# A mixture-of-experts decoder step: the sum transposes of an expert ahead of the down product of the expert before it

## The chip, the cores and the metric

The kernel runs on one core of a Trainium2 chip, from one launch. The metric is the device time of an execution in microseconds. Three executions of the kernel before took 1028.06, 1028.51 and 1025.3 us; the median is 1028.06 us.

## What is computed

One layer of a hybrid decoder for 520 tokens, 512 of a prompt and 8 of a sample batch, all in float32. A joint input projection feeds a recurrent branch and a sliding-window attention branch; both are projected back, gated and summed, and a LayerNorm follows. Behind it stands the part that this case is about, a mixture of 32 experts of which each token uses two:

```python
def expert_block(args):
    xi, e = args
    h = jax.nn.silu(xi @ w_gate[e]) * (xi @ w_up[e])
    return h @ w_down[e]
...
y = layer_norm(ALPHA * x1 + ff, ln2_g, ln2_b)
```

`w_gate` and `w_up` are 1024 x 512 for each expert and `w_down` is 512 x 1024, so an expert has three matrices of 2 MB in float32.

## The kernel before

The first half (to about 496 us of the profile) is the projections, the recurrence, the attention and the first LayerNorm. The router then builds tables that give each expert a block of up to 64 token rows. Each block is held as 128 half rows of 512 values in `xg`, so that both halves of a row lie on different partitions.

The expert stage runs over 32 experts. Each engine has its own instruction list, and the order within a list is the order in the code: there is no planner. For expert e:

- SyncE streams the weights through a ring of 11 slots of 2 MB (`load`, L497, with the transfers at L508 and L511). The order is `CHUNKS` (L130): the two halves of gate and up of expert e, then the down matrix of expert e-1. A load waits until the chunk 11 places before it has been read (`read_by`, L427): by the first half of a gate/up product, the second half, or a down product. The last down matrix comes in two halves (L559).
- GpSimd gathers the rows (`gather`, L715, transfer at L705; four buffers) and scatters the results (`scatter`, L724, transfer at L711). The gather of expert e+4 waits until the scatter of expert e has landed.
- TensorE (`expert`, L1136) does the gate/up product (`gate_up`, L1092, lines L1105 and L1106) in two halves that each wait for their weights, transposes the next expert's rows (`block_t`, L1080, line L1089), does the down product of the expert before (`down`, L1120, line L1132) and transposes the gate/up sums (`gate_up_t`, L1109, line L1117). The sums have to be copied out by ScalarE first. The last down product waits for its second half of weights halfway through.
- ScalarE (`expert`, L1395) copies the gate/up sums to SBUF (L1382), scales the residual rows (L1387) and takes the sigmoid of the transposed gate (L1393).
- VectorE (`expert`, L1959) copies the transposed rows (L1940), scales the down product's result and adds it to the rows (`out_rows`, L1942, line L1947), forms the hidden values with two multiplies (`hidden`, L1950, lines L1953 and L1957) and applies the LayerNorm's factors to the rows of expert e+2 (`scale_xg`, L1928).

The gate/up sums use three PSUM banks in turn, the down products three others, the row transposes bank 0, and the sum transposes bank 4. After the last expert SyncE waits for the last two scatters and reads the expert results back, and VectorE and ScalarE do the second LayerNorm.

Of the kernel before, what the change touches and what calls it, by code (L numbers as in the profile page):

```python
# [144 lines left out]
def build(nc, A, O):  # L145
    ctx = ExitStack()
    with ctx:
# [618 lines left out]
        def _(pe):  # L766
# [313 lines left out]
            def block_t(e):  # L1080

                pe.wait_ge(s_xs, 2 * e + 2)
                if e:
                    pe.wait_ge(s_xte, e)
                transpose_x(xg[e % NXG], s_xtp)

            def transpose_x(src, signal):
                for q in range(4):
                    last = nc.tensor.transpose(bank[0][:, q * P:(q + 1) * P], src[:, q:512:4], ident[:, :])  # L1089
                last.then_inc(signal, 1)  # L1090

            def gate_up(e):  # L1092
                pe.wait_ge(s_xte, e + 1)
                if e >= 3:
                    pe.wait_ge(s_gue, e - 2)
                for half, signal in enumerate((s_guh, s_gup)):
                    pe.wait_ge(*landed(e, half))
                    product_gu(bank[1 + e % 3], xt[e % 2], slot[place(e, half)], half).then_inc(signal, 1)
# [10 lines left out]
            def gate_up_t(e):  # L1109
                pe.wait_ge(s_gue, e + 1)  # L1110
                if e:
                    pe.wait_ge(s_hh, e)
                transpose_gu(gu[e % 2], s_gt)

            def transpose_gu(src, signal):
                for q in range(4):
                    last = nc.tensor.transpose(bank[4][:, q * P:(q + 1) * P], src[:, q:512:4], ident[:, :])  # L1117
                last.then_inc(signal, 1)

            def down(e):  # L1120
                pe.wait_ge(s_hh, e + 1)
                pe.wait_ge(*landed(e, 2))
                if e >= 3:
                    pe.wait_ge(s_ye, e - 2)
                product_down(bank[5 + e % 3], hT[e % 2], slot[place(e, 2)], s_yp, e == NE - 1)
# [10 lines left out]
            def expert(e):  # L1136
                gate_up(e)
                if e + 1 < NE:
                    block_t(e + 1)
                if e:  # L1140
                    down(e - 1)
                gate_up_t(e)

            block_t(0)
            for e in range(NE):
                expert(e)
                if e == 2:
                    pe.wait_ge(s_tabo, 1)
                    n_over = pe.value_load(ovT[0:1, NOV:NOV + 1], min_val=0, max_val=NOV)
# [288 lines left out]
        def _(dve):  # L1438
# [489 lines left out]
            def scale_xg(e):  # L1928

                x = xg[e % NXG][:, :]  # L1930
                dve.wait_ge(s_g[e % NXG], 16 * (e // NXG + 1))
                v.tensor_tensor(x, x, g1[:, :], ALU.mult).then_inc(s_xs, 1)  # L1932
                dve.wait_ge(s_xs, 2 * e + 1)
                v.tensor_tensor(x, x, b1[:, :], ALU.add).then_inc(s_xs, 1)

            def copy_xt(e):
                dve.wait_ge(s_xtp, e + 1)
                if e >= 2:
                    dve.wait_ge(s_gup, e - 1)
                v.tensor_copy(xt[e % 2][:, :], bank[0]).then_inc(s_xte, 1)  # L1940

            def out_rows(e):  # L1942

                x = xg[e % NXG][:, :]
                dve.wait_ge(s_fl, e + 1)
                dve.wait_ge(s_yp, e + 1)
                v.scalar_tensor_tensor(out=x, in0=bank[5 + e % 3], scalar=tabW[:, e:e + 1], in1=x,  # L1947
                                       op0=ALU.mult, op1=ALU.add).then_inc(s_ye, 1)

            def hidden(e):  # L1950

                dve.wait_ge(s_sgm, e + 1)
                v.tensor_tensor(sgm[e % 2][:, :, :], sgm[e % 2][:, :, :], t4[:, :, 0:CAP], ALU.mult).then_inc(s_h1, 1)  # L1953
                dve.wait_ge(s_h1, e + 1)
                if e >= 2:
                    dve.wait_ge(s_yp, e - 1)
                v.tensor_tensor(hT[e % 2][:, :, :], sgm[e % 2][:, :, :], t4[:, :, CAP:P], ALU.mult).then_inc(s_hh, 1)  # L1957

            def expert(e):  # L1959
                if e + 1 < NE:  # L1960
                    copy_xt(e + 1)
                if e:
                    out_rows(e - 1)
                hidden(e)
                if e + 2 < NE:
                    scale_xg(e + 2)

# [5 lines left out]
            for e in range(NE):  # L1973
                expert(e)
                if e == 2:
                    dve.wait_ge(s_tabo, 1)
                    n_over = dve.value_load(ovT[0:1, NOV:NOV + 1], min_val=0, max_val=NOV)
# [77 lines left out]
```

## Time and profile before

| | before |
|---|---|
| median of three runs | 1028.06 us |
| lowest and highest run | 1025.3 and 1028.51 us |
| span of the profiled execution | 1022.4 us |
| TensorE busy | 886.7 us (87%) |
| VectorE busy | 447.2 us (44%) |
| ScalarE busy | 284.0 us (28%) |
| GpSimd busy | 116.7 us (11%) |
| bytes moved | 263.16 MB, mean 257 GB/s |

The span goes from the first to the last instruction of the profiled execution. No other time of that execution is recorded; the median of the runs is 5.66 us longer than its span. The page cuts the span into 40 slices of 25.6 us and gives one digit per slice. Busy shares are means over stages with different limits, so the rows further down are read stage by stage. A matmul of this kernel in the expert stage has 64 columns of the array, and two of them run side by side (L1105 with L1106). In the chain and the timeline "SPq" is the transfer-issuing queue of SyncE, "PEld" the weight load of TensorE.

### The profile page before, as it was taken

What the parts mean: (1) busy time and instruction counts of PE and PEld (TensorE: products, weight loads), DVE (VectorE), ACT (ScalarE), POOL (GpSimd) and SP (SyncE); (2) the same over time, 40 slices, a digit from 0 to 9 for tenths busy, and PEclk for the clock granted to TensorE, in tenths of its full rate; (3) what the DMA queues carried; (4) which work ended last, traced back from release to release, by engine and by line L of the source; (5) the groups of instructions that cost most, each with busy time, mean ns of one, the idle gap of its engine ahead of it and who ended that gap; (6) DMA issues with size and microseconds to landing.
All of it is one profiled execution on the core that took longest, in us unless ns stands there. A gap on an engine that the chain in (4) does not pass through costs nothing.

```text
span 1022.4 us, 14534 instructions
## 1 busy us (share of the span) xinstructions
PE 886.7 (87%) x5897; PEld 615.2 (60%) x5897; DVE 447.2 (44%) x916; ACT 284.0 (28%) x540; POOL 116.7 (11%) x200
## 2 busy tenths in 40 slices
PE   7999999989999999999449999997787877777870
PEld 7899999888999999999433333332232322322330
DVE  5765867775656544533632223322222212222217
ACT  4766544444354422211402111111010110110123
POOL 1000300000000010030220121121111111111110
PEclk9999999989999999999759999999999999999995
DMA  8434522112212423259679999999999999999946
GB/s 236 164 84 83 181 84 75 52 42 83 83 42 83 82 85 90 83 201 377 254 277 391 422 422 419 421 419 422 422 421 422 422 421 423 421 422 421 422 174 247
DMA packets 86101, 263.16 MB, mean 257 GB/s; under 512 B 28783, under 2 KB 59659, under 8 KB 65394
## 3 DMA queue, kind: packets, MB, share of 16 engines
q1 hardware_dynamic: 78994, 246.94, 62.3%
q0 software_dynamic: 7040, 15.28, 4.0%
q8 instruction: 47, 0.77, 0.3%
q14 instruction: 20, 0.16, 0.1%
HBM read 257.36 MB, written 15.16 MB: 267 GB/s over the span
## 4 chain that ended last, share of the span: by engine, by line
PE 47%; SPq 26%; DMA 11%; DVE 8%; issue 4%; ACT 3%; POOL 0%; DVEq 0%; POOLq 0%; ACTq 0%
PE ps L803 32%; SPq L508 22%; SPq L511 4%; DMA xg<-x_half,idG 4%; PE ps L1105 3%; PE ps L1132 3%; DMA ff_half<-xg,idD 3%; DMA slot<-in_w_up 3%; PE ps L924 1%; PE ps L934 1%; PE ps L900 1%; DVE hL L1542 1%; DMA raw<-in_w_in 1%; PE ps L851 1%; PE ps L778 1%
## 5 line engine op out<-in xcount | busy, mean ns | idle before, releaser
L1105 PE MATMUL ps<-slot,xt 128*64 128x512 f32 x512 | 232.0, 600 | 48.8 <-DMA slot<-in_w_up 48.0
L1106 PE MATMUL ps<-slot,xt 128*64 128x512 f32 x512 | 232.6, 601 | 0.0
L1105 PEld LDWEIGHTS ps<-slot,xt 128*64 128x64 f32 x512 | 66.4, 138 | 185.8 <-issue 140.2
L803 PE MATMUL ps<-xTh,wh 128*128 128x260 f32 x688 | 143.2, 289 | 0.0
L803 PE MATMUL ps<-xTl,wh 128*128 128x260 f32 x688 | 139.7, 285 | 0.0
L803 PE MATMUL ps<-xTh,rawL 128*128 128x260 f32 x688 | 139.6, 285 | 0.0
L1132 PE MATMUL ps<-slot,hT 128*64 128x512 f32 x512 | 116.9, 597 | 18.4 <-issue 17.0
L1461 DVE TENSOR_TENSOR rawL<-raw,wh 128x1024 fp32r<-128x1024 f32 x68 | 84.1, 1241 | 67.1 <-ACT wh L1190 67.0
L803 PEld LDWEIGHTS ps<-xTh,wh 128*128 128x128 f32 x688 | 107.2, 191 | 7.1 <-issue 6.3
L803 PEld LDWEIGHTS ps<-xTl,wh 128*128 128x128 f32 x688 | 107.3, 191 | 0.0
L803 PEld LDWEIGHTS ps<-xTh,rawL 128*128 128x128 f32 x688 | 107.3, 191 | 0.0
L1382 ACT ACTIVATE gu<-ps 128x512 f32<-128x512 f32 x32 | 19.1, 597 | 292.3 <-PE ps L1106 292.3
L1940 DVE COPY xt<-ps 128x512 f32<-128x512 f32 x32 | 22.1, 691 | 154.4 <-PE ps L1089 154.4
L1190 ACT ACTIVATE wh<-raw 128x1024 fp32r<-128x1024 f32 x68 | 71.3, 1051 | 62.7 <-PE ps L803 44.6
L1132 PEld LDWEIGHTS ps<-slot,hT 128*64 128x64 f32 x512 | 37.8, 136 | 75.3 <-issue 72.3
L1947 DVE SCALAR_TENSOR_TENSOR xg<-ps,tabW,xg 128x512 f32<-128x512 f32 x32 | 24.0, 750 | 123.1 <-PE ps L1132 123.1
L1106 PEld LDWEIGHTS ps<-slot,xt 128*64 128x64 f32 x512 | 66.4, 138 | 0.0
L711 POOL DMA_INDIRECT ff_half<-xg,idD x32 | 32.8, 1025 | 176.6 <-DVE xg L1947 176.6
L1932 DVE TENSOR_TENSOR xg<-xg,g 128x512 f32<-128x512 f32 x32 | 22.1, 691 | 64.9 <-DMA xg<-x_half,idG 64.9
L1393 ACT ACTIVATE sgm<-ps 128x256 f32<-128x256 f32 x32 | 12.3, 383 | 135.1 <-PE ps L1117 135.1
L664 POOL TENSOR_TENSOR zT<-xTh,xTl 128x520 f32<-128x520 f32 x8 | 13.1, 1664 | 272.3 <-PE ps L934 204.9
L1275 ACT ACTIVATE sS<-sS,nm 128x256 f32<-128x256 f32 (+1 forms) x64 | 30.1, 471 | 46.2 <-DVE es L1581 46.2
(330 smaller groups left out, 1263.7 us busy)
## 6 DMA issues: line engine op xcount, KB each, us to landing
slot<-in_w_gate SPq DMA_DIRECT2D x64, 1024.0 KB, 30.3
slot<-in_w_up SPq DMA_DIRECT2D x64, 1024.0 KB, 31.7
slot<-in_w_down SPq DMA_DIRECT2D x31, 2048.0 KB, 33.0
raw<-in_w_in SPq DMA_DIRECT2D x18, 1024.0 KB, 5.2
raw<-in_w_in SPq DMA_DIRECT2D x16, 256.0 KB, 4.3
raw<-in_w_lru_out SPq DMA_DIRECT2D x4, 1024.0 KB, 4.9
raw<-in_w_attn_out SPq DMA_DIRECT2D x16, 256.0 KB, 4.5
raw<-in_w_o SPq DMA_DIRECT2D x4, 1024.0 KB, 5.3
```

The lines of the kernel that those rows point to most:

```text
L508: sp.dma_start(dst[:, 4 * n:4 * n + 4, :].rearrange("p j f -> p (j f)"), src).then_inc(signal, 16)
L511: sp.dma_start(dst[:, :, :].rearrange("p a b -> p (a b)"), src).then_inc(signal, 16)
L711: pool.indirect_dma_start(out=ff_half, out_offset=bass.IndirectOffsetOnAxis(ap=index[:, 0:1], axis=0), in_=src[:, :], in_offset=None, boun ...
L803: last = mm(out_of[:, a, 0:HT], w[:, k, :], x[:, k, a * HT:(a + 1) * HT], start=(k == 0 and n == 0), stop=(k == KT - 1 and n == 2))
L1105: mm(out[0:CAP, :], tokens, w[:, q, :], start=start, stop=stop)
L1106: last = mm(out[CAP:P, :], tokens, w[:, 4 + q, :], start=start, stop=stop)
L1132: last = mm(out[a * CAP:(a + 1) * CAP, :], h[:, q, :], w_down[:, 2 * q + a, :], start=(q == 0), stop=(q == 3))
L1190: sc.activation(whi(t), wcol(t, raw), ACT.Copy).then_inc(s_hi, 1)
L1275: sc.activation(sS[hh][:, j, lo:256], sS[hh][:, j, lo:256], ACT.Exp, bias=nm[:, hh, j:j + 1], accum_out=dn[:, hh, j:j + 1]).then_inc(s_ex, 1)
L1461: v.tensor_tensor(wcol(t, rawL), wcol(t, raw), whi(t).bitcast(F32), ALU.subtract).then_inc(s_lo, 1)
L1932: v.tensor_tensor(x, x, g1[:, :], ALU.mult).then_inc(s_xs, 1)
L1947: v.scalar_tensor_tensor(out=x, in0=bank[5 + e % 3], scalar=tabW[:, e:e + 1], in1=x, op0=ALU.mult, op1=ALU.add).then_inc(s_ye, 1)
```

## The change

In TensorE's list the transposes of the gate/up sums of expert e are put ahead of the down product of expert e-1. In VectorE's list the hidden product of expert e is put ahead of the scaled output of expert e-1. ScalarE's, GpSimd's and SyncE's lists, the semaphores, the buffers and the number of instructions stay the same. For expert 0, which has no down product ahead of it, the order is the same as before.

```diff
             def expert(e):
                 gate_up(e)
                 if e + 1 < NE:
                     block_t(e + 1)
+                gate_up_t(e)
                 if e:
                     down(e - 1)
-                gate_up_t(e)
...
             def expert(e):
                 if e + 1 < NE:
                     copy_xt(e + 1)
+                hidden(e)
                 if e:
                     out_rows(e - 1)
-                hidden(e)
                 if e + 2 < NE:
                     scale_xg(e + 2)
```

## Rows read from the trace of the kernel before

**Rows 1.** The page's slices: busy share of the DMA engines, and GB/s.

```profile
DMA  8434522112212423259679999999999999999946
GB/s 236 164 84 83 181 84 75 52 42 83 83 42 83 82 85 90 83 201 377 254 277 391 422 422 419 421 419 422 422 421 422 422 421 423 421 422 421 422 174 247
```

**Rows 2.** Windows: length, busy time per engine, granted clock, DMA share, GB/s.

```profile
532.00:536.00 4.00, 4.00 (x14) 1.22 (x12) 0.69 (x1) 0.00 (x0) 0.00 (x0) 0.59 0.00 0
540.00:544.00 4.00, 3.92 (x22) 1.90 (x22) 1.28 (x3) 2.87 (x4) 0.00 (x0) 1.00 1.02 426
552.00:556.00 4.00, 4.00 (x22) 1.53 (x20) 2.41 (x5) 0.38 (x1) 1.03 (x1) 1.00 0.97 412
600.00:650.00 50.00, 49.71 (x234) 17.97 (x230) 14.67 (x24) 6.35 (x12) 10.63 (x18) 1.00 1.01 420
900.00:950.00 50.00, 39.57 (x183) 15.05 (x178) 11.00 (x18) 5.18 (x10) 8.06 (x14) 1.00 1.01 421
985.00:986.00 1.00, 0.76 (x6) 0.56 (x4) 0.75 (x1) 0.20 (x1) 0.00 (x0) 1.00 0.08 33
```

**Rows 3.** The chain that ended last: start in us, length in us, what.

```profile
549.55 3.61 PE ps L1132 x16
554.91 6.70 DMA ff_half<-xg,idD
...
573.73 3.61 PE ps L1132 x16
...
674.72 3.00 SPq L508
```

**Rows 4.** Timeline, two down products in a row: start, length, instruction, idle time before.

```profile
698.45 3.65 PE L1132 MATMUL ps<-slot,hT 128*64 128x512 f32 x16 [0.75 <-issue]
...
714.57 3.66 PE L1132 MATMUL ps<-slot,hT 128*64 128x512 f32 x16 [0.89 <-issue]
```

**Rows 5.** Timeline behind the gate/up product of expert 0.

```profile
540.26 0.75 PE L1089 MATMUL ps<-ident,xg 128*128 128x128 f32 x4
540.44 0.60 ACT L1382 ACTIVATE gu<-ps 128x512 f32<-128x512 f32 x1 [33.85 <-PE ps L1106]
...
541.09 0.75 PE L1117 MATMUL ps<-ident,gu 128*128 128x128 f32 x4
```

**Rows 6.** Weight loads issued near 550 us: one with its landing, and the next.

```profile
L508 SPq DMA_DIRECT2D slot<-in_w_up x1: 441/441/441, 549.3 to 549.3; - x1
DMA to landing us min/median/max: 8.8/10.0/11.2
...
553.18 0.33 SPq L508 DMA_DIRECT2D slot<-in_w_gate  x1
```

**Rows 7.** Timeline from the last gate/up product to the last down product.

```profile
979.88 0.60 ACT L1382 ACTIVATE gu<-ps 128x512 f32<-128x512 f32 x1 [8.80 <-PE ps L1106]
...
981.43 3.65 PE L1132 MATMUL ps<-slot,hT 128*64 128x512 f32 x16 [1.60 <-issue]
985.01 0.75 PE L1117 MATMUL ps<-ident,gu 128*128 128x128 f32 x4
...
986.67 0.42 DVE L1957 TENSOR_TENSOR hT<-sgm,ps 128x256 f32<-128x256 f32 x1
987.14 3.65 PE L1132 MATMUL ps<-slot,hT 128*64 128x512 f32 x16 [1.38 <-DVE hT L1957]
```

**Rows 8.** Last weight loads by line: issues (us) and time to landing (us).

```profile
L511 SPq DMA_DIRECT2D slot<-in_w_down x1: 2103/2103/2103, 948.9 to 948.9; - x1
DMA to landing us min/median/max: 32.4/32.4/32.4
...
L559 SPq DMA_DIRECT2D slot<-in_w_down x2: 2177/2838/3499, 951.1 to 954.6; - x2
DMA to landing us min/median/max: 31.7/32.2/32.7
```

**Rows 9.** Timeline of the first down product, with no idle time marked before it.

```profile
549.49 3.65 PE L1132 MATMUL ps<-slot,hT 128*64 128x512 f32 x16
```

## The prediction

> **What bounds the kernel now.** I read the page's slices first, for the stage that the change touches. From the slice that ends near 562 us to the one that ends near 971 us the DMA row stands at 9 and the transfer row at 419 to 423 GB/s [rows 1]: the expert stage is a stream of weights. The windows say the same from both of its halves: at 600 to 650 us TensorE is busy for 49.71 of 50 us, at 900 to 950 us only for 39.57, and the transfers run at 420 and 421 GB/s with a DMA share of 1.01 in both [rows 2]. TensorE's load fell by a fifth and the stream did not notice. The chain of waits shows where the regime changes: up to some 674 us it runs over TensorE, scatter, gather and back to TensorE, and from 674.72 us it is the weight queue [rows 3].
>
> So there are two questions. Does the change alter when the stream runs dry, and what does it do after the last bytes have landed? Between lies a stage in which TensorE waits for weights: a down product starts at 698.45 us and the next one at 714.57 us, so an expert takes 16.12 us there [rows 4].
>
> The stream has one idle spot. It is empty at 532 to 536 us (0 GB/s), when all slots are filled and expert 0 has not yet released one, and full again at 540 to 544 us (426 GB/s) [rows 2]. Expert 0 has no down product ahead of it, so its order, and with it the restart of the stream, stays as it is.
>
> **The change part by part: TensorE in the catch-up stage (about 550 to 674 us).** Now the order is gate/up of e, x transposes of e+1, down of e-1, sum transposes of e; the last two swap. No instruction is added or removed and no DMA is moved. Expert 0 already shows the new neighbourhood: the x transposes start at 540.26 us and take 0.75 us, ScalarE copies the sums from 540.44 us, and the sum transposes start at 541.09 us, 0.08 us after the x transposes end [rows 5]. The new wait is thus 0.08 us where the x transposes cover the copy, and 0.65 us from the copy's start where nothing does. Behind that wait the down product is queued on TensorE, and VectorE's scaled output and its scatter wait for it. It now begins 0.75 + 0.08 = 0.83 us later.
>
> The catch-up stage goes round a loop: down at 549.55 us, scatter at 554.91, and after the gather the down product two experts later at 573.73 [rows 3], 24.18 us for two experts or 12.1 for one. The loop from a down product to the x transposes of four experts on stays, and after it the sum transposes now stand in the way of the next down: 24.18 + 0.83 = 25.0 us, 12.5 per expert. I take 0.4 us per expert as the loss; from below it is bounded by 0.08 (only the wait), from above by 0.83 (nothing given back in the loop). Over the ten or so experts of the stage TensorE falls 1 to 8 us behind, at 0.4 us some 4.
>
> I cost this at nothing, and the cover is the queue of weights. The first release that moves is that by the down product of expert 0. The load that waits for it is issued at 553.18 us; the one ahead of it, issued at 549.3 us, lands 11.2 us later, at 560.5 [rows 6]. The queue is thus fed 7.3 us before it would be empty, and a delay of 0.83 us is well inside that. Later the cover only grows, since an expert takes the queue 16.12 us and TensorE 12.1 (then 12.5). If the cover were gone, each microsecond would count in full.
>
> **VectorE in the same order.** The hidden product of e goes ahead of the scaled output of e-1. Its inputs come from the sum transposes that now run earlier, so it no longer stands behind the down product of e-1. Left in the old order, it would wait there and the swap on TensorE would gain nothing. A hidden multiply takes 0.42 us [rows 7]. The scaled output still waits for the same down product and the scatter for it; no index copy or transfer on GpSimd's or SyncE's queue is moved past anything.
>
> **The end.** Here alone the swap shortens the path. The last gate/up sums are copied from 979.88 us; the down product of expert 30 starts at 981.43 us, the transposes at 985.01, the hidden product's second instruction at 986.67, and the down product of expert 31 at 987.14 [rows 7]. Between the two down products, which are 3.65 us each, the path therefore holds transposes, sigmoid and two multiplies: 987.14 - 985.01 = 2.13 us.
>
> TensorE's idle 1.60 us ahead of 981.43 is labelled "issue". I read it as a landing: the weights of that product were issued at 948.9 us and took 32.4 us [rows 8], which gives 981.3. In the new order the sum transposes fall into this hole: 979.88 + 0.65 = 980.53 us start, 981.28 end, before the landing. So the down product of 30 stays at 981.43, ScalarE's sigmoid and the hidden product run under it: today they are done 987.09 - 985.76 = 1.33 us after the transposes end [rows 7], so now at 982.6, some 2.4 us to spare, and the down product of 31 can follow at 985.01. What is late next is the last weight transfer. Its two halves are issued at 951.1 and 954.6 us and take 32.7 and 31.7 us [rows 8], so they land near 983.8 and 986.3; at 985 to 986 us the stream is down to 33 GB/s [rows 2]. The second half is needed halfway through the product, at 985.01 + 1.8 = 986.8: 0.5 us to spare. All that follows (scaled output, scatter, read back, LayerNorm) hangs on this product and moves with it. Gain: 2.13 us, taken as 2.1; bounds 0 (the last half lands 2 us later) and 2.13.
>
> **Sum.** The profiled execution spans 1022.4 us; 1022.4 - 2.1 = 1020.3. The median of the runs, 1028.06 us, is 5.66 above that span, so 1020.3 + 5.66 = 1026.0 us, 0.2% less. The three runs themselves reach from 1025.3 to 1028.51. A measurement of this kernel can tell about 0.3%, 3.1 us, from no change, so the forecast lies under it.
>
> **The rivals.** *The hole of 1.60 us is TensorE's own.* If it is start-up time of the product and its waits and not a landing, the transposes can't hide in it: the product of 30 starts up to 1.5 us after them, at 982.8, and the gain is 2.13 - 1.4 = 0.7 us: 1027.4. Against it: at 549.49 us the same product with the same waits starts without any idle time ahead of it [rows 9], and the computed landing is within 0.2 us.
>
> *The last weights are the next wall.* If the second half is used or lands 2 us later than computed, the gain shrinks to nothing: 1028.0. For it speaks the small margin of 0.5 us.
>
> *TensorE's order is the bound after all, slower.* If the 0.42 us of the longer loop were paid by all 31 experts, that is 13 us: 1039 to 1041. It decides where an expert takes TensorE longer than the stream, 16.12 us; the loop would have to grow by 4.0 us per expert, ten times what I count, or the queue to run dry in the first 7.3 us. The share of 1.01 speaks against it. At its least this rival is the wait alone: expert 0's sum transposes stand 0.08 us on ScalarE's copy [rows 5], and 0.08 us for each of 31 experts is 2.5 us, which would eat the gain: 1028.4. The Trainium skill, PSUM — Partial Sum Buffer, section "Engine vs sequencer instructions", says that matmuls start and complete in program order, so a transpose that waits holds up a down product that could run; the wait of expert 0 fits that, and the sum has nothing for it because the weight queue covers it. A small form is likelier: a queue with fewer loads in flight loses some rate, as at 552 to 556 us, where the share is 0.97 and the rate 412 instead of 421 GB/s [rows 2]. Over 100 us of catch-up that would be 2 to 3 us: 1028 to 1029.
>
> *The change does nothing*: if the stream ended later than all of this, the time would stay. The stream ends at 986 us and the program at 1022, so the end is open to be shortened.
>
> **How the numbers follow.** Forecast 1026.0: 0.65, with 1.5 us either way for what runs differ by. Hole is TensorE's or the last weights are late (1027 to 1028): 0.20. Slower by a thinner stream (1028 to 1030): 0.10; by TensorE's order in all experts (1028.4, or 1039 and more): 0.02. The rest, 0.03, is a stream that happens to end earlier. The range 1023.4 to 1028.8 leaves out the loop and the ends of the others. Faster by over 0.3% means below 1025.0: a quarter of the forecast's chance, 0.16. Slower by over 0.3% means above 1031.1: 0.04. Within: 0.80.
>
> **What would show it.** In the changed kernel: the stream empty at the same place and at 420 to 422 GB/s from 560 to 970 us; its last bytes at 986 us; the down product of 30 at about 981.4 us, with the sum transposes ahead of it in the hole; the one of 31 right behind it, 2.1 us earlier than now; TensorE's loop at 25 us for two experts. It is wrong if the weight queue's part of the chain begins much later than 674 us and the stream ends later, if the hole is still there behind the transposes, or if the last product stops halfway.

## The result and the profile after

The changed kernel takes 1024.22 us (median of 20 runs), the kernel before 1025.54 us (median of 20). The ratio is 0.9979 with a 95% interval of 0.9971 to 0.9986: 2.1 us less, a small gain that the measurement tells from nothing. (The two medians lie only 1.3 us apart; the means, 1024.1 and 1026.2 us, lie 2.1 us apart.) One run of the changed kernel, 1143.47 us at a granted clock of 0.738 where the others have 0.956 to 0.960, fell in a slow state and enters no comparison. A second set of runs on another chip gave 0.9982 (0.9973 to 0.9991).

The profiled execution of the changed kernel spans 1022.7 us, 0.3 us *more* than that of the kernel before. The gain is in it all the same, and a second difference hides it. The slices show the same stream of weights as [rows 1]:

```profile
DMA  8434522112212423259678999999999999999956
GB/s 235 165 84 83 181 84 85 42 42 83 83 42 83 76 81 97 85 191 386 243 287 351 423 420 420 423 418 422 423 420 424 420 422 420 421 423 423 420 212 247
```

The windows that answer to [rows 2] (length, busy time per engine, granted clock, DMA share, GB/s) have the same share and rate in both halves of the stage, but the restart is later: at 540 to 544 us the stream is not yet full (293 instead of 426 GB/s).

```profile
540.00:544.00 4.00, 3.92 (x20) 1.52 (x17) 0.30 (x1) 0.91 (x2) 0.00 (x0) 1.00 0.84 293
...
600.00:650.00 50.00, 48.21 (x232) 18.80 (x232) 15.67 (x26) 7.57 (x14) 9.84 (x16) 1.00 1.01 421
900.00:950.00 50.00, 40.08 (x176) 15.41 (x178) 11.00 (x18) 4.77 (x9) 7.38 (x12) 0.97 1.01 421
```

The timeline of the restart shows why. The first gather of rows is issued at 521.71 us and its rows are scaled only at 530.54, 8.8 us later; the first slot is released, and its load issued, at 539.59.

```profile
521.71 1.15 POOL L705 DMA_INDIRECT xg<-x_half,idG  x1 [0.98 <-POOL idG L719]
...
530.54 0.69 DVE L1932 TENSOR_TENSOR xg<-xg,g 128x512 f32<-128x512 f32 x1 [9.28 <-DMA xg<-x_half,idG]
...
539.59 0.35 SPq L508 DMA_DIRECT2D slot<-in_w_gate  x1
```

In the kernel before the same three lines are these:

```profile
520.73 1.14 POOL L705 DMA_INDIRECT xg<-x_half,idG  x1 [0.98 <-POOL idG L719]
...
527.92 0.69 DVE L1932 TENSOR_TENSOR xg<-xg,g 128x512 f32<-128x512 f32 x1 [7.44 <-DMA xg<-x_half,idG]
...
536.94 0.35 SPq L508 DMA_DIRECT2D slot<-in_w_gate  x1
```

Up to here the two kernels have the same instructions in the same order, so these 2.65 us are not the change's: 0.98 us of them are there when the gather is issued, 1.64 us come with its landing. From the first release to the down product of expert 30 both take the same time: 981.43 - 536.94 = 444.49 us before [rows 7], 984.03 - 539.59 = 444.44 us after. Behind it lies the gain. The timeline of the end, which answers to [rows 7]:

```profile
982.48 0.60 ACT L1382 ACTIVATE gu<-ps 128x512 f32<-128x512 f32 x1 [13.34 <-PE ps L1106]
...
983.13 0.75 PE L1117 MATMUL ps<-ident,gu 128*128 128x128 f32 x4 [0.70 <-ACT gu L1382]
983.92 0.39 ACT L1393 ACTIVATE sgm<-ps 128x256 f32<-128x256 f32 x1 [0.23 <-PE ps L1117]
984.03 7.09 PE L1132 MATMUL ps<-slot,hT 128*64 128x512 f32 x32 [0.15 <-issue]
...
984.79 0.42 DVE L1957 TENSOR_TENSOR hT<-sgm,ps 128x256 f32<-128x256 f32 x1
...
991.60 0.75 DVE L1947 SCALAR_TENSOR_TENSOR xg<-ps,tabW,xg 128x512 f32<-128x512 f32 x1 [3.05 <-PE ps L1132]
```

The transposes run in the hole ahead of the down product of 30, the sigmoid and the hidden product under it, and the timeline merges both down products into one block of 32 matmuls: it shows no stop between them. From the start of the first to the last scaled output it is 991.60 - 984.03 = 7.57 us. Before it was 9.85 us, by this row:

```profile
991.28 0.75 DVE L1947 SCALAR_TENSOR_TENSOR xg<-ps,tabW,xg 128x512 f32<-128x512 f32 x1 [4.20 <-PE ps L1132]
```

From there to the end of the span both take 31.1 us. The gain is 9.85 - 7.57 = 2.28 us.

### The profile page after: what moved, and what is told of

Its sections match the earlier page's. It is cut to its first block, busy times and chain, and to the rows that moved or that the text cites. A ratio compares the mean times of both kernels' runs of the same rounds, so it can differ in the third digit from the quotient of the medians.

```text
span 1022.7 us, 14534 instructions
## 1 busy us (share of the span) xinstructions
PE 889.8 (87%) x5897; PEld 617.4 (60%) x5897; DVE 447.6 (44%) x916; ACT 284.2 (28%) x540; POOL 117.3 (11%) x200
## 4 chain that ended last, share of the span: by engine, by line
PE 47%; SPq 26%; DMA 11%; DVE 8%; issue 3%; ACT 3%; POOL 0%; DVEq 0%; POOLq 0%; ACTq 0%
PE ps L803 32%; SPq L508 22%; SPq L511 4%; DMA xg<-x_half,idG 4%; PE ps L1105 3%; PE ps L1132 3%; DMA ff_half<-xg,idD 3%; DMA slot<-in_w_up 3%; PE ps L934 1%; PE ps L900 1%; PE ps L924 1%; DVE hL L1542 1%; DMA raw<-in_w_in 1%; PE ps L851 1%; PE ps L995 1%
## 5 line engine op out<-in xcount | busy, mean ns | idle before, releaser
L1105 PE MATMUL ps<-slot,xt 128*64 128x512 f32 x512 | 236.2, 610 | 55.5 <-DMA slot<-in_w_up 54.8
L1106 PE MATMUL ps<-slot,xt 128*64 128x512 f32 x512 | 236.7, 611 | 0.0
L1105 PEld LDWEIGHTS ps<-slot,xt 128*64 128x64 f32 x512 | 68.6, 140 | 213.2 <-issue 171.7
L1106 PEld LDWEIGHTS ps<-slot,xt 128*64 128x64 f32 x512 | 68.6, 140 | 0.0
L1089 PEld LDWEIGHTS ps<-ident,xg 128*128 128x128 f32 x128 | 18.1, 209 | 41.6 <-DVE xg L1934 23.7
## 6 DMA issues: line engine op xcount, KB each, us to landing
slot<-in_w_up SPq DMA_DIRECT2D x64, 1024.0 KB, 31.6
```

The lines of the kernel that those rows point to most:

```text
L1105: mm(out[0:CAP, :], tokens, w[:, q, :], start=start, stop=stop)
L1106: last = mm(out[CAP:P, :], tokens, w[:, 4 + q, :], start=start, stop=stop)
```

## The experiments

The theory: the swap earns its 2.1 to 2.3 us between the last two down products and nowhere else, since the order of the other experts is covered by the queue of weights. The rivals are that the loop over the experts earns it, or that the loop pays for the new wait.

### The last expert alone, and all but the last

```diff
-                if e:
-                    down(e - 1)
-                gate_up_t(e)
+                if e == NE - 1:
+                    gate_up_t(e)
+                    if e:
+                        down(e - 1)
+                else:
+                    if e:
+                        down(e - 1)
+                    gate_up_t(e)
```

VectorE's list is split in the same way. The second kernel has the condition `e < NE - 1`.

> Both swaps made for the last expert alone, the old order for the other 31. Theory (the gain is all at the end, where transposes, sigmoid and hidden product leave the path between the last two down products): ratio 0.998, as with the full change, 2.1 to 2.3 us less than before; the last down product starts 3.5 us after the one before it, not 5.7. Rival (the order in the loop of 31 experts earns it): ratio 1.000.

> Both swaps made for all experts but the last. Theory (end alone, the rest covered by the queue of weights): ratio 1.000 within 0.001, the last down product 5.7 us after the one before it. Rival one (gain in the loop): 0.998. Rival two (the loop pays for the wait on ScalarE's copy, 0.08 us for each expert): 1.0025, or up to 1.013 at 0.42 us for each.

Measured: 0.9961 (0.9946 to 0.9976) with the last expert alone, 0.9999 (0.9990 to 1.0008) with all but the last. The end of the second kernel is the old one:

```profile
985.70 3.65 PE L1132 MATMUL ps<-slot,hT 128*64 128x512 f32 x16 [1.60 <-issue]
...
991.42 3.65 PE L1132 MATMUL ps<-slot,hT 128*64 128x512 f32 x16 [1.39 <-DVE hT L1962]
```

5.72 us lie between the two starts, as in [rows 7]. Thirty-one swapped experts are worth nothing and cost nothing that the interval can tell; one swapped expert, the last, is worth the whole gain.

The first number was lower than that of the full change, so both were run again on one chip.

> The changed kernel once more, beside the next three on one chip. Theory: 0.998, first release of a slot to the down product of expert 30 444.5 us, from there to the last scaled output 7.6 us.

> The swaps for the last expert alone, once more. Theory (the order of the other 31 is covered): the same as the full change within 0.001. Rival (the swaps in the loop cost something that the full change gives back): 0.001 to 0.003 faster than the full change, as the first pair of runs (0.9961 against 0.9979, intervals that touch) leaves open.

Measured: 0.9982 (0.9973 to 0.9991) for the full change, 0.9975 (0.9965 to 0.9986) for the last expert alone. The intervals overlap over most of their length. Whether the swaps in the loop cost something small, these runs don't settle; the run with all but the last bounds it at 0.08%.

### One engine alone

```diff
 TensorE alone:
+                gate_up_t(e)
                 if e:
                     down(e - 1)
-                gate_up_t(e)
 VectorE alone:
+                hidden(e)
                 if e:
                     out_rows(e - 1)
-                hidden(e)
```

> TensorE's swap alone, VectorE in the old order. Theory: the hidden product of expert 31 now stands on VectorE behind the scaled output of expert 30, which waits for that down product. The last down product starts after 3.6 + 0.2 + 0.75 + 0.9 = 5.4 us instead of 5.7: gain 0.2 to 0.3 us, ratio 0.9998. Rival (TensorE's order alone earns the gain): 0.998.

> VectorE's swap alone, TensorE in the old order. The scaled output of each expert and its scatter now wait for the next expert's hidden product, about 2.1 us longer, and with them the gather four experts on. Theory: the queue of weights covers that, ratio 1.000, the last down product stays 5.7 us behind the one before. Rival (the gather loop of the catch-up stage reaches the end): 2.1 us for each pair of the ten experts there, up to 10 us, ratio 1.01.

Measured: TensorE alone 0.9994 (0.9984 to 1.0003), VectorE alone 1.0002 (0.9993 to 1.0010). The timeline of the first at the end:

```profile
979.62 3.65 PE L1132 MATMUL ps<-slot,hT 128*64 128x512 f32 x16
983.38 0.75 DVE L1947 SCALAR_TENSOR_TENSOR xg<-ps,tabW,xg 128x512 f32<-128x512 f32 x1 [13.57 <-PE ps L1132]
984.49 0.42 DVE L1957 TENSOR_TENSOR hT<-sgm,ps 128x256 f32<-128x256 f32 x1
984.97 3.65 PE L1132 MATMUL ps<-slot,hT 128*64 128x512 f32 x16 [1.69 <-DVE hT L1957]
```

The sums are transposed in time, but the hidden product stands on VectorE behind the scaled output, which waits for the down product of 30. The next one starts 984.97 - 979.62 = 5.35 us after it instead of 5.71. TensorE's swap without VectorE's is worth a third of a microsecond, so both are needed. VectorE alone delays each scaled output and its scatter (at the end it starts 5.58 us after its down product instead of 3.76), and the queue covers that too.

### How much the queue covers

The changed kernel, with the sum transposes run idly two or six times more for each expert but the last (expert 0 too, whose order the change leaves alone):

```diff
+                for _ in range(2 if e < NE - 1 else 0):
+                    for q in range(4):
+                        nc.tensor.transpose(bank[4][:, q * P:(q + 1) * P], gu[e % 2][:, q:512:4], ident[:, :])
                 transpose_gu(gu[e % 2], s_gt)
```

> The changed kernel with the sum transposes done three times instead of once for each expert but the last (two idle repeats ahead of the real ones): 2 x 0.69 = 1.4 us more of TensorE for each expert, ahead of the down product. Theory (TensorE's lateness is covered by the queue): the time of the changed kernel, ratio 0.998 to 1.000; the stream stays near 421 GB/s. Rival (TensorE's order is the bound): 31 x 1.4 = 43 us more, ratio 1.04.

> The same with six idle repeats: 4.1 us more for each expert, some 16.3 us in all, just above the 16.12 us that the stream takes for one. By the decision point of the forecast (16.12 us) only what lies above it counts: up to 6 us, ratio 1.006 or less. By the account that TensorE starts with eleven slots filled and has to be through 32 experts when the stream ends, from 532 to 982 us, 14.1 us for each: (16.3 - 14.1) x 31 = 68 us more, ratio 1.066. If TensorE were the bound throughout: 128 us, 1.125.

Measured: 0.9992 (0.9981 to 1.0002) with two more, 1.0126 (1.0107 to 1.0144) with six more. A repeat costs less than I had put it: six take 3.15 us. The chain of the kernel with six:

```profile
602.91 3.58 PE ps L1135 x16
614.06 3.15 PE ps L1115 x24
617.68 3.58 PE ps L1135 x16
...
999.35 7.04 PE ps L1135 x32
```

An expert takes 617.68 - 602.91 = 14.77 us on TensorE, and the chain stays on TensorE to the end: it never catches up with the stream, although it needs less for an expert than the stream's 16.12 us. (That figure is one pair of down products; from 698.45 to 966.32 us of the kernel before, 17 experts, the mean is 15.76 us.) It starts behind, with eleven slots already filled. The first release in this run is at 539.40 us and the timeline has the down product of 30 at 999.27, so it starts 459.87 us after it, 15.4 more than in the changed kernel. Over 31 experts that is 0.5 us each; the point from which TensorE's time counts is an estimate of 14.77 - 0.50 = 14.3 us for an expert, not 16.12. The forecast's decision point was wrong, and so were the prices that I wrote ahead of this run: 1.006 or less rested on the 16.12 us, 1.066 on a repeat of 0.69 us, and 1.125 on no cover at all.

With two more, an expert takes 12.87 us in the catch-up stage, by these lines of the timeline, and the chain leaves TensorE for the weight queue later, at 724.08 us instead of 677.95:

```profile
604.60 3.65 PE L1135 MATMUL ps<-slot,hT 128*64 128x512 f32 x16
...
617.47 3.65 PE L1135 MATMUL ps<-slot,hT 128*64 128x512 f32 x16
```

The rival's 43 us do not come. From the first release to the down product of 30 it is 446.21 us, 1.8 more than in the changed kernel. Most of that is lost early: 10 to 15 us behind the first release (547.90 to 552.90 us) the stream moves 328 GB/s, in the changed kernel (549.59 to 554.59 us) 437, an estimate of 5 x 109 / 421 = 1.3 us. The repeats of expert 0 delay the down matrix's load that stands there (9.50 us behind the first release instead of 8.55), so this is a place that the change itself does not touch.

### The start of the stream

What the two profiles differed by lies ahead of the change. The theory for the part behind the gather's issue: the first gather lands late because the loads of the tenth and eleventh slot, issued around it, hold up its rows; then the stream stands empty until expert 0 releases a slot. One kernel holds both loads until the first gather has landed (and with them two loads of LayerNorm vectors that stand between them in SyncE's list), another only the second:

```diff
 Both loads held:
+            sp.wait_ge(s_g[0], 16)
             load(9)
...
 The second alone:
+            sp.wait_ge(s_g[0], 16)
             load(10)
```

> The changed kernel, with the loads of the tenth and eleventh slot held until the first gather of rows has landed. Theory (what the profiles differ by is when the first gather lands, 7.1 or 8.7 us after its issue, among the weights; the stream then stands empty until expert 0 releases a slot): the gather lands some 4 us earlier, the two held loads fill the gap, the stream's last part starts 2 to 4 us earlier and so does the end: ratio to the kernel before 0.994 to 0.996. Rival (the gather takes its time anyway): the held loads only delay the stream, 0 to 4 us more than the changed kernel, 0.998 to 1.002.

> The same with the eleventh slot's load alone held. Theory: the gather has half of the traffic against it, lands about 2 us earlier, and the end with it: 0.996. Rival: no change against the changed kernel, 0.998.

Measured: 0.9937 (0.9923 to 0.9951) with both held, 0.9947 (0.9933 to 0.9961) with one, against the kernel before. The intervals overlap, so these runs don't tell the two apart. The timeline with both held:

```profile
520.46 1.14 POOL L706 DMA_INDIRECT xg<-x_half,idG  x1 [0.98 <-POOL idG L720]
...
523.44 0.69 DVE L1933 TENSOR_TENSOR xg<-xg,g 128x512 f32<-128x512 f32 x1 [3.21 <-DMA xg<-x_half,idG]
...
532.21 0.35 SPq L508 DMA_DIRECT2D slot<-in_w_gate  x1
```

The rows are there 3.0 us after the gather's issue instead of 7.2 (before) or 8.8 (after), and 6.1 us with one load held; expert 0 starts and releases its slot that much earlier. In the windows the stream now stands almost still while the gather is under way (25 GB/s at 520 to 524 us), and the longer empty place behind it has been filled:

```profile
520.00:524.00 4.00, 0.00 (x0) 0.00 (x0) 0.77 (x2) 0.00 (x0) 2.64 (x4) 0.93 0.09 25
524.00:528.00 4.00, 2.30 (x8) 1.26 (x10) 1.84 (x4) 0.00 (x0) 2.29 (x4) 0.50 0.84 291
528.00:532.00 4.00, 4.00 (x15) 1.04 (x13) 1.06 (x2) 0.00 (x0) 0.40 (x2) 0.72 1.04 435
532.00:536.00 4.00, 4.00 (x22) 1.46 (x18) 0.00 (x0) 0.29 (x1) 0.00 (x0) 1.00 0.98 408
```

At 532 to 536 us, where the kernel before moves nothing [rows 2], this one moves 408 GB/s. If start and end are separate, their gains add. The old order with both loads held, and the swap of the last expert with both held:

> The kernel before, in the old order, with the two loads held until the first gather has landed. Theory (start and end of the stream are independent): the hold's gain alone, 0.9937 + 0.0021 = 0.9958, and 9.85 us from the down product of expert 30 to the last scaled output. Rival (part of the hold's gain needs the new order): nearer to 1.

> The swaps for the last expert alone with the two loads held. Theory: as the full change with the loads held, 0.9937 within 0.001. Rival as for the swaps of the last expert: 0.001 to 0.003 faster.

Measured: 0.9958 (0.9943 to 0.9972) and 0.9936 (0.9921 to 0.9952). The first is what the theory gave, 0.9937 + 0.0021, well inside its interval. The changed kernel with both loads held, 1020.14 us against 1026.61 before on that chip, beats both kernels of this case.

### All profiled executions in one table

Gather: issue of the first gather. Rows: from there to the scaling of its rows. First release: issue of the first weight load after expert 0 has read a slot. D: start of the down product of expert 30. Last output: start of the last scaled output. All in us, read from the timelines.

| kernel | gather | rows | first release | to D | D to last output | span |
|---|---|---|---|---|---|---|
| before | 520.73 | 7.19 | 536.94 | 444.49 | 9.85 | 1022.4 |
| after | 521.71 | 8.83 | 539.59 | 444.44 | 7.57 | 1022.7 |
| the same again | 523.30 | 8.92 | 541.21 | 444.65 | 7.57 | 1024.6 |
| last expert alone | 523.05 | 8.97 | 540.82 | 444.47 | 7.56 | 1024.1 |
| the same again | 521.57 | 8.87 | 539.40 | 444.37 | 7.57 | 1022.5 |
| all but the last | 523.15 | 8.99 | 541.23 | 444.47 | 9.86 | 1026.8 |
| TensorE alone | 519.22 | 7.18 | 535.26 | 444.36 | 9.49 | 1020.3 |
| VectorE alone | 523.75 | 9.01 | 541.36 | 444.65 | 9.86 | 1027.1 |
| two repeats more | 519.85 | 8.70 | 537.90 | 446.21 | 7.56 | 1023.3 |
| six repeats more | 521.43 | 8.89 | 539.40 | 459.87 | 7.58 | 1038.0 |
| changed, one load held | 523.80 | 6.12 | 538.64 | 444.58 | 7.56 | 1021.9 |
| changed, both loads held | 520.46 | 2.98 | 532.21 | 446.59 | 7.56 | 1017.5 |
| last expert alone, both held | 520.98 | 2.97 | 533.19 | 446.28 | 7.56 | 1018.3 |
| old order, both held | 521.80 | 2.99 | 534.75 | 445.31 | 9.86 | 1021.2 |

What lies behind the last output is 31.1 to 31.3 us in each, and 31.6 with two repeats more. The column "to D" hardly moves with the order of the engines (444.36 to 444.65 us without repeats or hold): the stream sets it. With both loads held it is longer, as the stream is then moving again before the first release. The column "D to last output" holds the whole change. The first release varies by 6 us between the kernels without the hold, which are the same up to there; that is also how far the runs of the kernel before lie apart (1022.54 to 1028.51 us). Of these 6 us, 4.5 are there when the gather is issued, 1.8 come with its rows. The hold shortens the second part; what makes the first part vary was not tested and stays open.

## Why the prediction was right or wrong

**The size and its place** were right. Forecast: 2.1 us, 0.2%, all between the last two down products. Measured: 0.21%, and 2.28 us in the profiles. The 0.15 us above the 2.13 is that two down products in a row take 7.09 us together, not 3.58 + 3.65: I let the second start where the transposes had started.

**What can be told from no change** is the step that failed. I wrote that a measurement of this kernel can tell about 0.3%, 3.1 us, from no change, that the forecast lies under it, and gave 0.80 to a time within that. With 20 runs of each kernel the interval, 0.9971 to 0.9986, is 0.15% wide and leaves out 1. The change is a gain of 0.21%, small and real; I had the mechanism for it worked out and still called it no difference, from the spread of three runs (1025.3 to 1028.51 us). That spread is what single executions differ by, not what the comparison of many can tell.

**The base of the sum** was mis-sized. I set the span of 1022.4 us 5.66 us under the median and added that. Span and time of one execution, where both are known, differ by 1024.51 - 1022.7 = 1.81 us. The 5.66 mixed two executions: the profiled one had released its first slot at 536.94 us, earlier than all but one of the others without the hold. With 20 runs the median before is 1025.54 and the forecast would have been 1023.4. That the range from 1023.4 to 1028.8 held the time, 0.8 us above its end, was in part luck: the median of three, on which the base rested, was 2.5 us above that of twenty.

**The hole of 1.60 us is a landing**: right. The rival that it is TensorE's own start-up, 1027.4 us, falls: after the change the transposes lie in the hole and 0.15 us of it is left. The down product of 30 keeps its distance from the start of the stream (444.44 against 444.49 us), and the landing of its weights says the same: issued at 951.5 us, they took 32.5, which gives 984.0, and the product starts at 984.03.

```profile
L511 SPq DMA_DIRECT2D slot<-in_w_down x1: 2257/2257/2257, 951.5 to 951.5; - x1
...
DMA to landing us min/median/max: 32.5/32.5/32.5
```

**The last weights**: right that they don't stop the product, wrong in the margin. In the changed kernel the second half is issued at 957.2 us and takes 31.6, by the weight loads of line L559:

```profile
L559 SPq DMA_DIRECT2D slot<-in_w_down x2: 2171/2796/3421, 953.8 to 957.2; - x2
...
DMA to landing us min/median/max: 31.6/32.1/32.6
```

It lands near 988.8 us. Halfway through the last product, three quarters through the block of both, is an estimate of 984.03 + 7.09 x 3/4 = 989.3. But the weight loads of TensorE run ahead of the matmuls, and the first one of that half waited for the landing:

```profile
988.35 0.17 PEld L1132 LDWEIGHTS ps<-slot,hT 128*64 128x64 f32 x2 [0.26 <-issue]
988.90 0.14 PEld L1132 LDWEIGHTS ps<-slot,hT 128*64 128x64 f32 x2 [0.38 <-DMA slot<-in_w_down]
989.21 0.17 PEld L1132 LDWEIGHTS ps<-slot,hT 128*64 128x64 f32 x2 [0.17 <-issue]
```

It started 0.55 us after the one before it, where the others have 0.43. The 0.5 us that the sum had to spare were not there: the weight load was 0.12 us late, and the one behind it was back in step, so no stop shows in the block of 32 matmuls. The same wait of 0.38 to 0.39 us stands in every other profile with the new end, but for the one with six repeats, where TensorE comes later than these weights and the load keeps the step of 0.43. The rival of the last weights was that near: they are the next wall for any earlier start of this product.

**The cover of the catch-up stage**: right that it is covered, wrong in the sizes. The chain of the changed kernel, beside [rows 3]:

```profile
564.87 3.61 PE ps L1132 x16
570.21 6.63 DMA ff_half<-xg,idD
577.93 8.88 DMA xg<-x_half,idG
589.55 3.61 PE ps L1132 x16
...
613.83 3.61 PE ps L1132 x16
...
677.95 2.50 SPq L508
```

The loop takes 613.83 - 589.55 = 24.28 us for two experts, as before (24.18), not the 25.0 that I added up. The chain reaches the weight queue 677.95 - 539.59 = 138.4 us after the first release, before it was 137.8: TensorE falls 0.6 us behind in that stage, not 4. It falls behind once, at the first down product (552.90 - 539.59 = 13.31 us after the first release, before 12.55), and the next ten experts take as long as before (121.4 us, before 121.6): the term of 0.4 us per expert was mis-sized, it is nothing. The transposes do stand in the loop: from the landing of a gather to the down product it is 589.55 - 586.81 = 2.74 us, before 2.24 (573.73 - 571.49, from the lines below). But the transfers gave it back: from the start of a scatter to the landing of the gather behind it is 16.1 to 16.6 us in the changed kernel, 16.6 to 17.2 before. Why they took less is not shown.

```profile
554.91 6.70 DMA ff_half<-xg,idD
562.71 8.78 DMA xg<-x_half,idG
573.73 3.61 PE ps L1132 x16
```

And the point from which TensorE's lateness counts is near 14.3 us for an expert, not 16.12.

**The new wait** of 0.08 us per expert was mis-sized as well. Expert 1, in its x transposes and sum transposes:

```profile
551.46 0.75 PE L1089 MATMUL ps<-ident,xg 128*128 128x128 f32 x4
552.23 0.75 PE L1117 MATMUL ps<-ident,gu 128*128 128x128 f32 x4
```

0.02 us lie between the two: the x transposes cover ScalarE's copy, so there was next to no wait to pay, and the run with the end left in the old order (0.9999) shows no cost. Only the last expert, which has no x transposes to cover the copy, waits longer, 0.70 us, and that lies in the hole ahead of the down product of 30. The Trainium skill, PSUM — Partial Sum Buffer, section "Engine vs sequencer instructions", has matmuls start and complete in program order. The trace agrees: the down product stands behind the transposes in every expert, in the last one behind transposes that waited.

**VectorE's order**: right in the main. I wrote that without it the swap would gain nothing; it is worth 0.36 us at the end.

## What to carry to other kernels

In this stage, which a stream of transfers bounds, the order of the engines was worth nothing that these runs can tell until the stream's last bytes; in a stage like it, look for the gain of a reordering in the last iteration first, and make it there with the whole chain of engines moved together. Before calling a small, worked-out gain "no change", ask how many runs will measure it. Compare two profiles piece by piece from a common event, here the first released slot, since a difference ahead of the change can hide it. How long an engine may be late is not set by its pace against the stream's alone, but also by how far behind it starts.

## What was not expected of the hardware

A gather of 128 half rows landed 7.2 to 9.0 us after its issue while 2 MB weight loads were in flight, after 6.1 us with one of the two loads held back, and after 3.0 us with both. That one small transfer, on the path ahead of a stream of 444 us, moved the end of the whole program: holding back two loads of 2 MB, which are themselves part of the stream that bounds it, made the program 0.42% faster (0.9958) with no other change.
